# Third unit's end: the preceding unit's last value rows, sum and norm directly behind the output projection, ahead of both routings

### What is the reference?

```python
def peer(x, w_q, sub_keys, u_tab, v_tab):
    qry = (xt @ w_q).reshape(T, PEER_HEADS, 2, PEER_HALF)
    s = jnp.einsum('thpc,pnc->thpn', qry, sub_keys)
    sv, si = lax.top_k(s, PEER_HALF_TOPK)
    cand = (sv[:, :, 0, :, None] + sv[:, :, 1, None, :]).reshape(...)
    cv, ci = lax.top_k(cand, PEER_TOPK)
    ...
    expert = (i1 * PEER_NKEYS + i2).reshape(T, PEER_HEADS * PEER_TOPK)
    gate = jax.nn.softmax(cv, axis=-1)
    ...
        h = jnp.einsum('td,ted->te', xb, u_tab[eb])
        act = gelu(h) * gb
        return jnp.einsum('te,ted->td', act, v_tab[eb])

def reference(x, mem, ...):
    for i in range(DEPTH):                     # DEPTH = 2
        if i % 2 == 0:
            mix = gated_deltanet(...)
        else:
            mix = stick_breaking(q, k, v)
        mem_o = memory_attention(qm, mem, mem_w_kv[i])
        y = jnp.concatenate([mix, mem_o], axis=-1) @ w_out[i]
        x = layer_norm(DN_ALPHA * x + y, ln_mix_g[i], ln_mix_b[i])
        f = peer(x, peer_w_q[i], peer_keys[i], peer_u[i], peer_v[i])
        x = layer_norm(DN_ALPHA * x + f, ln_ffn_g[i], ln_ffn_b[i])
```

### What was edited?

On VectorE, for the third unit alone, `experts.rest(1)`, `norm_start(1, 1)` and `hat(1, 1)` (the last value rows of the preceding unit, its sum with the residual and its norm) move from between the two routings to directly behind the output projection, ahead of `final_wide(2)`. On ScalarE the expert steps left and the matching `norm(1, 1)` (the inverse root of the variance) move ahead of the copies of the scores. The second unit keeps its order.

```diff
+    RESIDUAL_FIRST = 2
...
@@ ScalarE: queries(u)
                 norm(0, u, 1)
                 query(u, 0, 0)
                 query(u, 0, 1)
+                if u == RESIDUAL_FIRST:
+                    experts.rest(u - 1)
                 tile_turned(u, 1)
                 query(u, 0, 2)
                 query(u, 0, 3)
+                if u == RESIDUAL_FIRST:
+                    norm(1, u - 1)
                 if u in WIDE_UNITS:
                     act.wait_ge(wide_read, WIDE_UNITS.index(u) + 1)
                 scores(u, 0)
...
                 query(u, 1, 3)
                 scores(u, 1)
-                if u in RESIDUAL_BESIDE_QUERIES:
+                if u in RESIDUAL_BESIDE_QUERIES and u != RESIDUAL_FIRST:
                     norm(1, u - 1)
...
@@ VectorE
+            def residual(u):
+
+                experts.rest(u)
+                norm_start(1, u)
+                hat(1, u)
+
             def between_tiles(u):
 
-                if u in RESIDUAL_BESIDE_QUERIES:
-                    experts.rest(u - 1)
-                    norm_start(1, u - 1)
-                    hat(1, u - 1)
+                if u in RESIDUAL_BESIDE_QUERIES and u != RESIDUAL_FIRST:
+                    residual(u - 1)
                 elif u == len(UNITS) - 1:
...
                 out_projection(u)
+                if u == RESIDUAL_FIRST:
+                    residual(u - 1)
                 if u in WIDE_UNITS:
                     final_wide(u)
```

### What does the profiler show before the change?

The page is one execution under the profiler, slowest core; times in us unless marked ns, Lnnn a source line. Parts: engine busy times, 40 slices in busy tenths (PEclk is TensorE's granted clock), DMA queues, the critical chain, the costliest instruction groups (busy, mean ns, idle before and its releaser), DMA issues. The chain is left out here.

```text
span 2699.2 us, 28428 instructions
## 1 busy us (share of the span) xinstructions
PE 2279.0 (84%) x11428; PEld 1891.1 (70%) x11428; DVE 1667.2 (62%) x2369; ACT 569.0 (21%) x1056; POOL 765.6 (28%) x553
## 2 busy tenths in 40 slices
PE   7999998999878878899999749959999788077675
PEld 6888887898767667788788637858888678032222
DVE  1233331257788884678657767787677777874554
ACT  1332221122422222031104310320343111010100
POOL 1000000002333231422233433213344332454452
PEclk9999999999988878899999869979999889589998
DMA  4431124467977775988899989879999998989997
GB/s 179 149 117 63 65 84 177 174 234 287 367 281 281 269 269 199 421 322 342 341 412 379 401 336 407 335 284 368 386 391 370 360 403 330 355 353 423 376 423 286
DMA packets 95905, 809.81 MB, mean 300 GB/s; under 512 B 10592, under 2 KB 10656, under 8 KB 12064
## 3 DMA queue, kind: packets, MB, share of 16 engines
q0 software_dynamic: 73728, 536.90, 50.2%
q1 hardware_dynamic: 22048, 271.11, 25.3%
HBM read 799.58 MB, written 8.39 MB: 299 GB/s over the span
## 5 line engine op out<-in xcount | busy, mean ns | idle before, releaser
L1978 DVE CUSTOM_DVE_ANT_0 UR<-UR,X 128x2048 f32<-128x2048 f32 x256 | 588.2, 2298 | 209.1 <-DMA UR<-in_peer_u,idx 201.9
L700 POOL DMA_INDIRECT VR<-in_peer_v,idx x253 | 385.0, 1522 | 1086.8 <-DVE VR L2016 908.3
L700 POOL DMA_INDIRECT UR<-in_peer_u,idx x256 | 364.7, 1425 | 807.1 <-DVE idx L1963 571.5
L2016 DVE SCALAR_TENSOR_TENSOR VR<-VR,coef 128x2048 f32<-128x2048 f32 x186 | 437.1, 2350 | 106.4 <-DMA VR<-in_peer_v,idx 103.5
L1184 PE MATMUL acc<-VR,diag 128*128 128x512 f32 x472 | 230.8, 638 | 146.8 <-DMA VR<-in_peer_v,idx 69.7
L1184 PEld LDWEIGHTS acc<-VR,diag 128*128 128x128 f32 x472 | 92.0, 204 | 285.0 <-issue 166.5
L825 PE MATMUL acc<-XT,W 128*128 128x256 f32 x1024 | 268.4, 409 | 0.0
L760 PE MATMUL banks<-W,MIX 128*128 128x256 f32 x1032 | 236.1, 391 | 21.9 <-DMA W<-in_out_chunks 15.4
L752 PE MATMUL banks<-XT,W 128*128 128x256 f32 x1152 | 252.7, 381 | 0.0
L752 PEld LDWEIGHTS banks<-XT,W 128*128 128x128 f32 x1152 | 219.5, 191 | 32.9 <-issue 3.2
L760 PEld LDWEIGHTS banks<-W,MIX 128*128 128x128 f32 x1032 | 202.1, 197 | 55.3 <-issue 26.5
(11 more groups left out here) (353 smaller groups left out, 2692.6 us busy)
## 6 DMA issues: line engine op xcount, KB each, us to landing
W<-in_gdn_chunks SPq DMA_DIRECT2D x28, 2048.0 KB, 8.5
W<-in_sb_chunks SPq DMA_DIRECT2D x28, 2048.0 KB, 11.8
W<-in_out_chunks SPq DMA_DIRECT2D x32, 1536.0 KB, 10.3
W<-in_query_chunks SPq DMA_DIRECT2D x24, 2048.0 KB, 9.0
W<-in_kv_chunks SPq DMA_DIRECT2D x8, 2048.0 KB, 8.5
X<-in_x SPq DMA_DIRECT2D x3, 2048.0 KB, 9.6
R<-in_wide_norms SPq DMA_DIRECT2D x4, 1024.0 KB, 8.8
UR<-in_peer_u,idx POOLq DMA_INDIRECT x256, 10.8
```

The source lines that it names most:

```text
L700: pool.indirect_dma_start(ring[:, n % RING, :], None, rows, bass.IndirectOffsetOnAxis(idx[:, u % 2, t, s:s + 1], 0)).then_inc(landed[n % R ...
L1978: dve.tensor_tensor_reduce(a, a, X[:, TU * UNITS[u][1] + k // SLOTS, :], 1.0, 0.0, ALU.mult, ALU.add, hdot[:, gi, k % GROUP:k % GROUP + 1] ...
L2016: dve.scalar_tensor_tensor(out=a, in0=a, scalar=c, in1=VR[:, m % RING, :], op0=ALU.mult, op1=ALU.add).then_inc(v_freed[m % RING], 1)
```

### How long did it take before?

| what | value |
|---|---|
| time, median of 3 runs | 2693.1 us (2692.55 to 2702.75) |
| the profiled execution's own time | 2701.22 us |
| its span | 2699.2 us |
| PE busy | 2279.0 us (84%) |
| DVE busy | 1667.2 us (62%) |
| ACT busy | 569.0 us (21%) |
| POOL busy | 765.6 us (28%) |
| bytes read from HBM | 799.58 MB, 299 GB/s over the span |

### Faster or slower?

The edit cost 0.68% of the run time.

The kernel takes 2711.1 us (median of 11 runs, 2706.3 to 2718.2) against 2693.1 us (median of 11, 2683.0 to 2702.8): 18 us slower, ratio 1.0068 with a 95% interval of 1.0052 to 1.0083, so 14 to 22 us. Single executions of either kernel lie up to 10 us from their median. The two that were profiled (spans 2699.2 and 2704.3 us) are a slowish one of before and a quick one of after, so the difference is read from where the two traces stand at the same piece of work and not from the spans. Up to 1716 us the two stand within 0.1 us of each other.

The account below looks back on a forecast made before the run. PE, idle 19.91 us until the norm and nearly always busy afterwards, bounds the kernel; its transposes start 23 us later, late gathers add perhaps a few us or nothing. Forecast 2715 us, 2702 to 2726; slower 0.80, same 0.16, faster 0.04.

Parts of the forecast that it names:

- a shift of its start: At the fourth unit's transposes on PE: nearly always busy from 1801.38 on, PE should pass a later start to the end almost whole.
- The residual part alone: On DVE from 1716.5: value rows and three dots without routing, then sum, statistics and norm, done near 1795, only 8 us sooner.
- The count of rows: On DVE from 1716.5: twelve value rows left, the first two ending near 1726, the third near 1730, the twelfth near 1784.
- The price of a gather: In the value ring, two gathers in flight: 8.4 us from issue to use, so a pair of values costs 11 to 12 us.
- The chain to PE: Behind the norm: affine passes 9.5 us to 1805, routing 14.8 us, exponential, copies and scores 4 us; transposes start near 1824.
- The late gathers: The new unit's first U gathers, behind routing, start some 36 us later: perhaps a few us more on DVE, or swallowed later.
- The sum of 23 us for PE's start: Through affine passes, routing, copies and last scores, the fourth unit's transposes start near 1824 instead of 1801.4, plus 23 us.
- the longer last step: Between routing's differences and the fourth unit's transposes: ScalarE's last query copies and PE's last scores, put at 4 us.
- the two ways that the forecast left open: For the first U gathers starting some 36 us later: they cost perhaps a few us more on DVE, or are swallowed later.

### Why was the prediction right, and where its steps were off?

**Main cause.** The kernel became 18 us slower (2693.1 to 2711.1 us, ratio 1.0068, 1.0052 to 1.0083) because the third unit's first routing, which used to run in DVE's waits for V rows (the gathered rows of the value table), now comes behind them and behind the norm of the preceding unit. DVE's idle time for V gathers in that stretch rose from 9.6 to 29.3 us, and routing wrote the indices of the unit's own gathers 31.6 us later (1818.99 instead of 1787.40). About 20 us of that are the added waits and about 12 us the last V row, the sum, the statistics and the norm, which used to follow the indices. The next unit then starts late on two engines: PE's projections of the fourth unit begin at 1827.81 instead of 1810.37, 17.4 us late, and DVE's sixth dot product of the third unit's experts stands at 1849.83 instead of 1829.09, 20.7 us late. Each of the two is a cause by itself. The kernel before with PE's start alone put 18.7 us later took 21 us more (15 to 28). With the gathers alone put 32 us later it took 10 to 21 us more, though PE started on time. The losses do not add, since PE, ScalarE and DVE wait for each other in the next unit.

**What bounds the kernel here.** The forecast said that PE is idle 19.91 us until the norm of the preceding unit's rows is done, and is nearly always busy behind it, so that a shift of its start passes to the end almost whole. The shift did pass: the trace after keeps a distance of 18.6 us from the fourth unit's third projection on PE (1860.37 instead of 1841.77) to 2093 us, and the run with PE alone late lost about what it was made late by. The reason given holds for the first part of the way only. In the kernel before PE was busy for 282.20 us of the 290 from 1810 to 2100, but for 234.57 of the 399 from 2300 to 2699, where it waited 69.7 us for V gathers and 68.9 us for ScalarE; neither the forecast nor a run says why the shift lasts there.

**The residual part alone.** It was forecast to end near 1795, 8 us sooner; it ended at 1788.8, 14 us sooner. The count of rows was off: eleven value rows were left and not twelve (three dot products and eleven rows stand behind 1716 in both traces; in the kernel before four of the eleven came ahead of routing and seven within it). One row at the forecast's pace, ten rows in 54 us, is 5.4 us, and that is the whole difference at the last row, which ended at 1778.60 instead of near 1784. The sum, the statistics and the norm took 10.2 instead of 10.8 us. The price of a gather, 8.4 us from issue to use and taken from a single row, was wrong both ways and came out even. The third row was used at 1735.30 instead of 1730, 14.1 us behind its issue at 1721.16, and from there nine rows took 43.3 us instead of 48.6, with four gathers at 5.5 to 5.8 us (the first issued 1737.93, used 1743.49). That this cancelled was luck.

**The chain to PE.** Affine passes of 9.4 us, the copy of the scores behind them, routing to the differences, the exponential, the copies of the last query groups, the last scores. Affine passes, routing and the rest were forecast at 9.5, 14.8 and 4 us and measured at 9.4 (1788.7 to 1798.1), 14.7 (1799.35 to 1814.04) and 4.9 us (1814.04 to 1818.96). DVE's wait of 1.25 us for the copy of the scores was not in the sum. The order of waits in the trace is the one forecast. PE gained nothing from the sooner norm.

**The late gathers.** Here a step was off. The third unit's own first gathers were forecast 36 us late (31.6 measured) and called worth "perhaps a few us more" or nothing. With the exponential put last on ScalarE, which takes the forecast's whole chain to PE away (projections at 1814.04, 3.7 us late), the changed kernel still took 2709.2 us, ratio 1.0063 (1.0041 to 1.0085). What the forecast missed is a second path from the gathers to PE. ScalarE takes the gelu of the unit's first eight dot products ahead of its copy of the next unit's first projection, and PE needs the bank of that copy. The eighth dot product ended at 1863.98, the copy at 1866.04, and PE, which had stalled for 5.76 us, stood 10 us late behind it. So the chain through the exponential is real but not alone: cutting it does not buy the loss back. Gathers only 16 us late cost nothing (ratio 1.0004, 0.9982 to 1.0025). In the kernel before the copies began at 1841.71 and PE came to the bank at 1856.75, and these gathers made the eighth dot product only 5.2 us late. DVE too has slack there: before, it waited 6.98, 4.1 and 6.5 us for PE's norm vectors between 1850 and 1889.

**The time.** 2715 us was forecast, 2702 to 2726, and 2711.1 us measured. The sum of 23 us for PE's start was 5 us too long (17.6 us measured at the transposes), since the twelfth row that was not there weighed more than the copy and the longer last step. The measured 18 us fit PE's late start of 17.4 us alone. The late gathers were swallowed, one of the two ways that the forecast left open, but because PE was late too: after the change ScalarE's copies of the first projections began at 1862.44, and PE came to their bank at 1875.34.

**What stays open.** In the run with the exponential last, PE and DVE stand 10 to 12 us late at 1890, and the time is 11 to 23 us longer; in the run with only the gathers late they stand 9 to 12 us late, and the time is 10 to 21 us longer. The first of these traces had reached the stretch 2.0 us later than the kernel before and the second 1.7 us earlier. Whether the rest is scatter or a later cost of the DMA stream, which moved 129 instead of 254 GB/s from 1766 to 1820 after the change, was not settled. No run puts the copy of the first projection ahead of the gelu, which would show what the second path is worth. Scatter is large in that part: from the same dot product (the fourteenth of the third unit's) to the end, three traces with PE's start as before took 807.8, 799.0 and 796.5 us, and the trace after the change 794.3. The 807.8 is the kernel before itself, so its span hides most of the loss.

### What carries over to other kernels?

Count what a waiting block of work has between its waits before you move it: eleven rows paced by two gathers in flight took some 3 us less alone than with 20.5 us of routing among them, so pulling them together frees little and pushes the filler behind. Follow every buffer and every in-order queue from the moved block to the next unit; here a scratch region shared by affine vectors and scores, and one exponential ahead of unrelated copies, turned a norm that was ready 14 us sooner into a start 17 us later, and one gelu ahead of an unrelated copy let late gathers reach PE. And when a cut of one chain buys nothing back, look for a second engine that is late by about as much: make each late alone in the old kernel.

### What did the runs show of the hardware?

After the change, a gather of 128 rows (1 MB) by GpSimd took 5.5 to 5.8 us from issue to use in the four cases issued between 1737.93 and 1748.70, with one other gather in flight. Five others of the same stretch took 9.5 to 14.1 us. Weight loads of 2 MB were issued at 1716.77, 1723.92, 1753.47, 1760.62 and 1770.38, each shortly ahead of or during one of the five, and none from 1723.92 to 1753.47, where the four lie. That the loads are the reason was not tested.

PE's clock falls in the long waits. The same 16 score multiplications took 2.02 us before and 3.75 us after its 34.81 us wait. The stretches that hold them, before first (length, busy PE, granted clock, DMA share, GB/s):

```profile
1779.00:1782.00 3.00, 2.02 (x16) 1.00 0.81 235
```

```profile
1815.00:1819.00 4.00, 3.58 (x17) 0.50 0.02 4
```

The granted clock is 1.00 of 2.4 GHz in the first and 0.50, which is 1.2 GHz, in the second. The Trainium skill's page "TensorE: Matmul & The Clock Gate", Part 1, describes these two levels and calls the slower one the default from which activity releases the array. The trace agrees, with 0.50 behind the wait, 0.91 from 1819 to 1824 under the transposes, 0.50 again from 1828 to 1831 behind the next wait of 4.72 us, and 1.00 from 1835. The cost is small here: these scores account for about 1.7 us of the 17.4 us. A stall of 5.76 us was enough as well: with the exponential last on ScalarE, the four norm broadcasts behind that stall took 2.07 us, where they took 1.02 in the kernel before, and the projection behind them 15.79 instead of 14.08 us, at a granted clock of 0.50 from 1866 to 1870.
